# Second mixer, unit 9 of each pair: projection products placed ahead of the pending value products and the unit's turns

## The edit

The plan's flag `early_fill`, which units 0 and 1 of a pair had, is set for unit 9 too. Before, the steps of unit 9 were: scores of unit 10, the pending value products of unit 8 with the gate product and the add, the second reduction of unit 10, the turn and copy of unit 9, the exponentials of unit 10, the projection products. After, they are: scores of unit 10, both reductions, the exponentials, the projection products, then the pending value products with the gate product and the add, and the turn and copy of unit 9. In pair 7 the same holds without projection products.

```diff
         to_cmp = nxt is not None and nxt["b"] == "cmp"
-        early_fill = phase == "b" and j < 2
+        early_fill = phase == "b" and (j < 2 or j == 9)
         hold = nxt is not None and held(un, gs)
```

## The program it belongs to

```python
def nsa_branches(q, qpos, ck, cv, gather_sel, wk, wv, wpos, table):
    logits = einsum('nqgrd,ncgd->ngrqc', q, ck) * ATTN_SCALE
    p_cmp = masked_softmax(logits, cvalid)
    o_cmp = einsum('ngrqc,ncgd->nqgrd', p_cmp, cv)
    ...
    logits = einsum('nqgrd,ngqld->ngqrl', q, ks) * ATTN_SCALE + bias
    p_sel = masked_softmax(logits, svalid)
    o_sel = einsum('ngqrl,ngqld->nqgrd', p_sel, vs)
    o_win = window_attend(q, qpos, wk, wv, wpos, WINDOW_B, table)
    return o_cmp, o_sel, o_win

def b_finish(x, o_cmp, o_sel, o_win, z, gl, gate, w_out):
    ob = stack([o_cmp, o_sel, o_win], axis=2)
    mix = sum(sigmoid(gl)[..., None] * ob * silu(z), axis=2)
    return x + gate * (mix @ w_out)
```

## The kernel as it stood

| | |
|---|---|
| time before, median of 3 runs | 1625.36 us (1620.45 to 1627.73) |
| profiled execution, own time | 1620.9 us |
| span of the profiled execution | 1619.1 us |
| TensorE busy | 1543.5 us, 95% of the span |
| VectorE busy | 926.3 us, 57% |
| ScalarE busy | 614.5 us, 38% |
| GpSimd busy | 484.7 us, 30% |
| chain that ended last | PE 90%, DVE 3%, SP's queue 2%, issue 2%, ACT 2%, DMA 1% |
| second mixer, a pair | 103.6 us in the trace, pairs 0 to 6 from about 697 to 1423 us |

### One profiled run, no edit

The page is one execution under the profiler, slowest core; times in us unless marked ns, Lnnn a source line. Parts: engine busy times, 40 slices in busy tenths (PEclk is TensorE's granted clock), DMA queues, the critical chain, the costliest instruction groups (busy, mean ns, idle before and its releaser), DMA issues.

```text
span 1619.1 us, 31918 instructions
## 1 busy us (share of the span) xinstructions
PE 1543.5 (95%) x11930; PEld 1418.8 (88%) x11930; DVE 926.3 (57%) x2453; ACT 614.5 (38%) x1358; POOL 484.7 (30%) x294
## 2 busy tenths in 40 slices
PE   3989999998999999899999999999999999997997
PEld 1989899997899998899999999999999999986897
DVE  6544554457727244565655557555565565668555
ACT  4433333344127143234344344443443434444113
POOL 2222422225901533472121211212122121168570
PEclk9999999999899989899999999999999999999999
DMA  9333333334412345101120311201110010143832
GB/s 347 111 119 112 112 111 112 112 112 168 172 59 74 111 145 151 45 23 35 39 55 24 85 37 30 89 15 43 32 36 27 24 44 24 31 117 90 288 109 105
DMA packets 82738, 144.64 MB, mean 89 GB/s; under 512 B 19186, under 2 KB 54290, under 8 KB 82290
## 3 DMA queue, kind: packets, MB, share of 16 engines
q1 hardware_dynamic: 69354, 128.11, 24.2%
q10 hardware_dynamic: 10288, 8.46, 1.6%
q0 software_dynamic: 2944, 6.04, 1.3%
HBM read 128.44 MB, written 19.35 MB: 91 GB/s over the span
## 4 chain that ended last, share of the span: by engine, by line
PE 90%; DVE 3%; SPq 2%; issue 2%; ACT 2%; DMA 1%; POOL 0%; DVEq 0%; ACTq 0%
PE PS L1086 17%; PE PS L1088 17%; PE PS L1087 17%; PE PS L1372 10%; PE PS L1385 10%; PE PS L1352 5%; PE PS L1353 5%; PE PS L1517 2%; PE PS L1362 2%; PE PS L1314 1%; PE PS L1381 1%; PE PS L1334 1%; ACT PT L1756 1%; DMA WR<-w_ada 1%; SPq L644 1%
## 5 line engine op out<-in xcount | busy, mean ns | idle before, releaser
L1086 PE MATMUL PS<-HT_r,WR_r 128*128 128x344 f32 x1296 | 430.6, 332 | 3.5 <-POOL WR_r L712 2.9
L1088 PE MATMUL PS<-HT_r,WR_r 128*128 128x344 f32 x1296 | 416.1, 321 | 0.0
L1087 PE MATMUL PS<-XT_r,WR_r 128*128 128x344 f32 x1296 | 415.9, 321 | 0.0
L710 POOL TENSOR_TENSOR WR_r<-WR,ONE 128x1024 fp32r<-128x1024 f32 x58 | 113.5, 1956 | 930.6 <-DMA WR<-w_b 596.7
L1748 ACT ACTIVATE PB<-PB,NM 128x257 f32<-128x257 f32 (+9 forms) x384 | 248.9, 650 | 138.5 <-DVE NM L2163 138.2
L1086 PEld LDWEIGHTS PS<-HT_r,WR_r 128*128 128x128 f32 x1296 | 246.3, 190 | 5.7 <-issue 4.9
L1087 PEld LDWEIGHTS PS<-XT_r,WR_r 128*128 128x128 f32 x1296 | 246.0, 190 | 0.0
L1088 PEld LDWEIGHTS PS<-HT_r,WR_r 128*128 128x128 f32 x1296 | 245.6, 190 | 0.0
L2176 DVE COPY PT<-PS 128x256 f32<-128x256 f32 (+2 forms) x192 | 121.5, 633 | 203.8 <-PE PS L1372 203.8
L1372 PE MATMUL PS<-CST,PB 128*128 128x128 f32 (+1 forms) x1360 | 210.2, 280 | 4.8 <-ACT PT L1756 3.0
L1756 ACT ACTIVATE PT<-PS 128x512 f32<-128x512 f32 (+2 forms) x192 | 104.1, 542 | 285.9 <-PE PS L1372 285.9
(11 more groups left out here) (332 smaller groups left out, 2453.9 us busy)
## 6 DMA issues: line engine op xcount, KB each, us to landing
WR<-w_ada SPq DMA_DIRECT2D x64, 512.0 KB, 4.7
WR<-w_b SPq DMA_DIRECT2D x32, 512.0 KB, 3.3
WR<-w_a SPq DMA_DIRECT2D x16, 512.0 KB, 5.2
STR<-scratch SPq DMA_DIRECT2D x128, 48.0 KB, 1.9
XT<-x SPq DMA_DIRECT2D x8, 516.0 KB, 7.0
HT<-x SPq DMA_DIRECT2D x8, 516.0 KB, 7.0
HT<-x_mid SPq DMA_DIRECT2D x8, 516.0 KB, 5.1
STR<-scratch SPq DMA_DIRECT2D x128, 32.0 KB, 1.9
```

The costliest lines, as they stand in the source:

```text
L1086: pe.matmul(out, hw[:, k, :], high, start=(k == 0), stop=False)
L1087: pe.matmul(out, hw[:, k, :], low, start=False, stop=False)
L1088: return pe.matmul(out, lw[:, k, :], high, start=False, stop=(k == NC - 1))
```

## Measured

Run time went up by 0.74%.

| | before | changed |
|---|---|---|
| median, 5 runs each | 1620.45 us (1618.47 to 1627.73) | 1634.29 us (1631.91 to 1640.7) |
| ratio, 95% interval | | 1.0074 (1.0054 to 1.0093) |
| the same two again, on another occasion | 1623.34 us (19 runs) | 1636.9 us (4 runs), ratio 1.0101 (1.0060 to 1.0142) |
| profiled execution: time, span | 1620.9, 1619.1 us | 1633.43, 1631.6 us |
| TensorE, VectorE, ScalarE busy | 1543.5, 926.3, 614.5 us | 1548.1, 926.8, 614.6 us |

The change makes the kernel slower: by 13.8 us between the two medians of the first occasion, by 12 us going by the ratio. The work is the same: VectorE and ScalarE are busy as long as before.

The account below looks back on a forecast made before the run. The prediction took TensorE to bound the kernel. Its terms, zero for each of the seven pairs and a 0.3 us gain in the last pair, led to a forecast of 1625.0 us, range 1620.5 to 1628.5.

Parts of the forecast that it names:

- The step that failed: Unit 9, first seven pairs: permuting TensorE's gapless 3.19 us block of projection products, value products and turns costs zero per pair.
- the later add: Unit 9, VectorE: gate product and add wait about 1.9 us longer, the add ending near 962.7 us, without delaying TensorE.
- 0.7 us of slack: Middle pair, unit 9: the copy behind the later add ends at 964.7 us, value products needing it start at 965.42.
- the last pair: Unit 9 without projection products: taking the reduction out from behind the add gains 0.1 to 0.5 us.
- The wait of 2.4 us: Last pair, unit 9: TensorE waits for a reduction behind a 2.44 us add; most comes back one unit later.
- The rival named: Seven pairs: the later add makes TensorE wait, 7 x 1.9 = 13 us, 1638.5 us; slower by over 0.5%: 0.04.

## Looking back

### Why the prediction was wrong

The prediction was 1625.0 us, within a range of 1620.5 to 1628.5, with a chance of 0.04 for slower by over 0.5%. The measured time is 1634.29 us, outside the range. The ratio to before is 1.0074.

**The main cause: the moved products had to wait for their PSUM bank.** In pairs 0 to 6 the projection products of unit 9 now stand ahead of 1.2 us of value products and turns. They write PSUM bank 7, from which VectorE still has to read out the projection products that ended in unit 8. TensorE waited for that operation (L2035) 7 times, 6.2 us in all. Its busy time grew too, by 0.3 us a pair (from 102.89 to 103.20 us in a middle one), as products that had overlapped in the rows no longer did, and so a pair grew from 103.63 to 104.79 us: 7 x 1.16 = 8.1 us. With nothing changed in the changed kernel but the bank of these products (3, idle at that time, in place of 7) and every engine in the same order, the pair was 103.64 us and the kernel 8.3 us faster (1628.58 against 1636.9 us). This agrees with the Trainium skill, Perfetto Trace Analysis, section Matmuls, which says that independent groups of matmuls should rotate through different PSUM banks, so that one can be read out under the next.

**The step that failed** was "with no idle time before it, the sum for each of the seven pairs is zero": the move of the products ahead of the value products and turns was put at nothing, and it cost 1.16 us a pair. That a stretch has no idle time shows that each piece could start at its old place, not that it can start at a new one. The rows of before gave the answer: L2035 ended at 958.58 + 0.50 = 959.08 us, and the products started at 959.40 us, 0.32 us later, behind 959.40 - 958.18 = 1.22 us of value products and turns. Take those 1.22 us away and 0.90 us are short. In the changed kernel TensorE was idle for 0.89 us there, and the products started 1.05 us later behind the scores than with the other bank. The wait is in the code as well: the first product of a third waits until the third that had its bank before is read out. The prediction did not look at it. (It also took the two parts that change places as about 1.9 and 1.3 us; by the row at 959.40 us they are 1.97 and 1.22 us.)

**Right: the later add.** The gate product and the add of unit 8 end later, and the prediction said that TensorE would not notice, with 0.7 us of slack. The copy behind them ended at 972.74 + 0.69 = 973.43 us, and the value products that need it started at 974.64 us, 1.2 us later and with no idle time before them. With the new order on VectorE and ScalarE alone, a pair took 103.63 us, as before.

**Wrong in sign, as far as the runs tell: the last pair.** It has no projection products in unit 9, only VectorE's reduction and ScalarE's exponentials move ahead, and a gain of 0.1 to 0.5 us was forecast. The wait of 2.4 us did come back one unit later, as forecast (2.17 us). VectorE then reached a small step of the decode part 0.5 to 1.0 us earlier, but in both orders that step ended only with a split that GpSimd had under way, and the product of TensorE that hangs on it started 49.52 to 49.54 us after the pair's landmark (its first value products of the compressed branch) in all eight traces. So the gain was lost there: TensorE came earlier and idled longer or ran at the lower clock.

What came next made the last pair longer. In four of five traces with the new order TensorE's granted clock was 0.50 to 0.73, so partly or wholly at 1.2 GHz, from 50 to 54 us into the pair. It was 1.00 (2.4 GHz) in all three with the old order. In those four the reductions of the next scores started 0.5 to 0.9 us later. Of the two VectorE operations behind them (L2190, L2196), the old order had the first end with one GpSimd split and the second start 0.02 us ahead of the next, and they took 0.74 and 0.43 us. Now they arrived just after a split had started: in three of the four they took 2.3 and 2.1 us, in one 0.17 and 2.47 us. TensorE's turns that need them started 56.5 to 58.4 us after the landmark, where the other four traces have 54.3 us.

From the pair's landmark to the end the traces have 198.4 us in the mean of five, against 194.7 us in the mean of three, so 3.7 us. With the new order in the last pair alone the kernel took 1627.16 us against 1624.13 us, 1.0017 times before (0.9998 to 1.0036). Two other kernels that have it and lack the waits for the bank (the moved products in bank 3; the new order on VectorE and ScalarE alone) were 1.0031 and 1.0050 times before, both clear of 1, so its size is only known as some 3 to 8 us. That the operations wait for GpSimd agrees with the Trainium skill, SBUF — State Buffer, section Who interferes with whom: a VectorE instruction with two SBUF inputs (L2190 has them) and a GpSimd instruction that reads SBUF exclude each other, and "Issue order, not op shape, decides who blocks."

**The two parts are all of it, within 0.15%.** With the products in the other bank and the last pair in its old order, the kernel took 1623.93 us against 1624.13 us, ratio 1.0001 (0.9986 to 1.0015).

**The rival named was the wrong one.** The strongest way to end slower was given as 13 us, 1638.5 us, by TensorE waiting for the late add in seven pairs. (7 x 1.9 us on 1625.36 us gives 1638.7.) The total is of that size, but no such wait exists in any trace, and the kernel that has the late add without the moved products kept the pair at 103.63 us.

**What the two first traces would have misled about.** Their spans differ by 12.5 us, close to the timed difference, but 5.8 us of that lie ahead of the change, and the last pair is 1.3 us faster in them. Over eight traces of programs that are alike up to there, the first 700 us varied by 5.8 us. In one, VectorE's split of the queries came 0.09 us after a GpSimd split and took 5.58 us in place of 3.47. The granted clock from 170 to 180 us was 1.00 in three traces, which reached the second mixer's first landmark at 698.1 to 699.4 us, 0.72 in one (699.8 us), and 0.66 in four (701.3 to 703.8 us). Why it was lower in five was not tried: in one of the four TensorE had idled 2.93 us just ahead, in the other three not over 0.95 us, and in the one at 0.72 2.11 us.

**What stays open** is why TensorE's clock was low at 50 to 54 us in four of the five traces and not in the fifth. Read in windows of 1 us, it was at 0.50 for a stretch in all eight, behind 2.2 to 2.5 us of idle time. In the three with the old order and in the fifth the stretch was over by 49 us; in the other four it lasted to 53 us or longer. That the low clock makes VectorE late, and so makes it lose to GpSimd, is read from the order of events in the traces. No run held GpSimd back to show it.

### What to carry to other kernels

Before a piece of work is moved forward on a saturated engine, list every wait of that piece at its new place, buffer reuse above all, and compare the end of each releaser with the new start; a full engine at the old place says nothing on this. If a bank or buffer is idle in that stretch, use it along with the move. Where VectorE and GpSimd run side by side, a shift of some tenths of a microsecond can cost two to four (here a VectorE operation of 0.17 us took 2.3 us when it came 0.1 us later), so look at several traces before a last stretch is called unchanged.

### What the runs showed of the hardware

A VectorE operation of eight elements per partition (L2190) took 0.17, 0.74 or 2.28 us, by where GpSimd stood when it arrived: together with a GpSimd split, 0.72 us before the end of one, or 0.10 us after the start of one. A difference in arrival of about 0.1 us decided between the first and the last. One loss can bring the next: GpSimd's following operation was issued 0.10 us before VectorE's, so L2196 waited as well, twice 2 us in a row. A bubble on TensorE cost more than its length: 0.89 us of idle time lengthened the pair by 1.16 us, since the products on both sides of it no longer overlapped (1.05 us of later start) and the second product behind it came 0.10 us later than usual.
